# Last expert's rows added to x by 0/1 products instead of a scatter, and a fifth weight chunk kept early

## The edit

- The last expert's rows are no longer scattered. ScalarE and VectorE scale its down product out of PSUM into `y_rows` (96 x 1024), VectorE makes a 0/1 matrix `last_tok` (96 x 512) of slot against token, and TensorE adds their product to x's sum in PSUM, two products for each of four tiles.
- x is loaded back when the scatter of the expert ahead of the last has landed.
- The dummy products between the bias products go. The two products of the second block's bias by distance move between the last expert's first two down chunks.
- The last transposed activation goes to a buffer of its own (`glu`), and no longer waits until `act_t` is read.
- A fifth chunk (the last down chunk of expert 18) is loaded early and kept. Its slot lies over `gain`, so the loads of the final norm's and the second block's first gain move behind the last scatter.

```diff
-        ring = at("ring", 0, [P, RING + KEEP, CW])
+        ring = at("ring", 0, [P, RING + KEEP + 1, CW])
...
                 if c == 3:
+                    moe_load(sp, NE - 2 - REST, KT + 3, RING + KEEP)
                     for t in range(T):
                         sp.wait_ge(row_tile[t], 32)
...
-            turn(na * 12, e, e + 2, e + 2)
+            turn(na * 12, e, e + 2, e + 2, (7,))
...
-            sp.wait_ge(m_scat, n1 * 48 + 64)
+            sp.wait_ge(m_scat, n1 * 48 + 16)
...
-            load_gain(4, [(n_h, NS["xattn"] + T)])
-            load_gain(5, [(n_h, NS["ffn"] + T)])
             pool.dma_start(oh_b[:, :], A["onehot"]).then_inc(rel_dma, 16)
+            pool.dma_start(row_of[:, :], A["const"][:, C_ALL:]).then_inc(rel_dma, 16)
...
+        def last_block(g, j):
+            return ps[QUAD * j:QUAD * j + QUAD, g // 2, QF * (g % 2):QF * (g % 2) + QF]
...
-            scatter(pool, n1, n1 * 2 + 1, idx[1])
+            load_gain(4, [])
+            load_gain(5, [])
...
             act.wait_ge(m_used, n1 * 12 + 12)
-            y_evacuate(n1 * 48 + 16, n1 + 2, slot_s[:, 1, :], 5)
+            act.wait_ge(m_idx, n1 + 2)
+            for g in range(GROUPS):
+                for j in range(2):
+                    i = act.activation(y_rows[QUAD * g:QUAD * g + QUAD, QF * j:QF * j + QF], last_block(g, j), ACT.Copy,
+                                       scale=slot_s[QUAD * j:QUAD * j + QUAD, 1, g:g + 1])
+            i.then_inc(m_y, 1)
...
-            dve.wait_ge(m_scat, n1 * 48 + 64)
+            for t in range(T):
+                i = dve.tensor_scalar(last_tok[:, t * P:(t + 1) * P], row_of[0:CAP, :], 4.0 * P * t, last_row1[:, 0:1],
+                                      ALU.add, ALU.is_equal)
...
+            for g in range(GROUPS):
+                for j in range(2, 4):
+                    i = dve.tensor_scalar(y_rows[QUAD * g:QUAD * g + QUAD, QF * j:QF * j + QF], last_block(g, j),
+                                          slot_s[QUAD * j:QUAD * j + QUAD, 1, g:g + 1], None, ALU.mult)
...
-            act_transpose(0, 8)
             with dve.Fori(0, n1) as i:
+                act_transpose(i, i * 12 + 8)
...
-                act_transpose(i + 1, i * 12 + 20)
+            act_transpose(n1, None, glu)
...
-            for t in (3, 0, 1, 2):
-                if t == 3:
-                    pe.wait_ge(m_y, n1 + 1)
-                if t == 0:
-                    pe.wait_ge(m_y, n1 + 2)
-                    pe.wait_ge(rel_fs, 2)
-                if t != 3:
-                    keep_warm(pe, 0, 1)
...
+            for t in (0, 1, 3):
+                down_bias(t)
+            pe.wait_ge(last_sel, 3)
+            pe.wait_ge(m_y, n1 + 2)
+            def last_rows(t):
+                final_part(t, last_tok[:, t * P:(t + 1) * P], y_rows, CAP)
+
+            last_rows(0)
+            last_rows(1)
+            down_bias(2)
             for t in range(T):
                 pe.wait_ge(row_tile[t], 48)
-                for n in range(2):
-                    last = mm(bd_banks(t)[:, n, :], ident, x[:, t, 512 * n:512 * n + 512], start=False, stop=True,
-                              skip_group_check=True)
-                last.then_inc(bd_done, 1)
+                final_part(t, ident, x[:, t, :], P, stop=True).then_inc(bd_done, 1)
+                if t < 2:
+                    last_rows(t + 2)
...
             for c in range(4):
-                down_chunk(c, 8 + c, n1 * 16 + 16, 5)
-            pe.wait_ge(rel_dma, 32)
-            pe.matmul(ps[0:DH, 0, :], rel_w[:, :], oh_b[:, 0:512], start=True, stop=True)
-            pe.matmul(ps[0:DH, 1, 0:SPAN - 512], rel_w[:, :], oh_b[:, 512:SPAN], start=True, stop=True).then_inc(rel_f, 1)
-            keep_warm(pe, 2, 1)
+                down_chunk(c, 8 + c, n1 * 16 + 16, 0, glu)
+                if c == 0:
+                    pe.wait_ge(rel_dma, 48)
+                    pe.matmul(ps[0:DH, 2, :], rel_w[:, :], oh_b[:, 0:512], start=True, stop=True)
+                    pe.matmul(ps[0:DH, 5, 0:SPAN - 512], rel_w[:, :], oh_b[:, 512:SPAN], start=True, stop=True).then_inc(rel_f, 1)
```

More of the change, by code:

```diff
@@ L58, in shape_constants @@
     p = np.arange(P)
-    c = np.zeros((P, C_ALL), np.float32)
+    c = np.zeros((P, C_ALL + P), np.float32)
     c[:, C_IDENT:C_IDENT + P] = np.eye(P)
@@ L79, in shape_constants @@
     c[:, C_EXP:C_EXP + NE] = np.arange(NE)
-    c[:, C_EYE:] = n[None, :] % NE == p[:, None] % NE
+    c[:, C_ALL:] = 4 * np.arange(P)[None, :] + p[:, None] // QUAD
+    c[:, C_EYE:C_EYE + MAXB + 1] = n[None, :] % NE == p[:, None] % NE
     s = np.arange(SEQ)
@@ L192, in program @@
         sel_w = at("sel_w", K(30.25), [P, T, CAP])
+        y_rows = at("y_rows", K(31.75), [CAP, D])
+        last_tok = at("last_tok", K(43), [CAP, SEQ])
+        last_row = at("last_row", K(45.25), [P, GROUPS])
+        last_row1 = at("last_row1", K(45.375), [CAP, 1])
         one = at("one", K(30.25), [P, T, CAP])
         h_first = at("h_first", K(12), [P, 2, D])
+        row_of = at("row_of", K(11.5), [P, P])
         xe_first = at("xe_first", K(21), [P, GROUPS, QF])
@@ L336, in program @@
         b_in, b_top, b_left = sem("bias_loaded"), sem("bias_bf16_part"), sem("bias_remainder")
-        m_raw = [sem(f"m_chunk_loaded{i}") for i in range(RING + KEEP)]
+        m_raw = [sem(f"m_chunk_loaded{i}") for i in range(RING + KEEP + 1)]
         m_used = sem("m_chunk_used")
@@ L344, in program @@
         m_one, m_rows = sem("m_first_selection"), sem("m_first_rows")
-        m_y, m_scat, xg_zero, held = (sem(s) for s in ("m_y", "m_scattered", "xg_zero", "m_held"))
+        m_y, m_scat, last_sel, held = (sem(s) for s in ("m_y", "m_scattered", "xg_zero_then_last_rows", "m_held"))
         x_set = sem("x_rows_set")
@@ L595, in m_slot @@
         def m_slot(s):
-            return ring[:, (2, 0, 1, 5, 8, 3, 6, 4, 7, 11, 12, 13, 14, 9, 10, 15)[s], :]
+            return ring[:, (2, 0, 1, 5, 8, 3, 6, 4, 7, 11, 12, 13, 14, 9, 10, 15, 16)[s], :]
         def moe_load(sp, e, j, q):
@@ L617, in moe_loads, with turn @@
             na = sp.value_load(n_blk[0:1, 1:2], min_val=NE - 2 - REST, max_val=MAXB - 2 - REST)
-            def turn(used, e_now, e_next, e_after):
+            def turn(used, e_now, e_next, e_after, skipped=()):
                 for q in range(RING):
+                    if q in skipped:
+                        continue
                     sp.wait_ge(m_used, used + (q + 1))
@@ L702, in gpsimd_program @@
             pool.dma_start(rows[:, :], A["rows"].to_broadcast([P, R_ALL])).then_inc(rows_in, 16)
-            pool.dma_start(const[:, P:], A["const"][:, P:]).then_inc(rows_in, 16)
+            pool.dma_start(const[:, P:], A["const"][:, P:C_ALL]).then_inc(rows_in, 16)
             for t in range(MT):
@@ L738, in gpsimd_program @@
                 pool.wait_ge(row_tile[t], 32)
-            moe_moves(pool)
+            moe_moves(pool, load_gain)
             def final_rstd(t):
@@ L751, in gpsimd_program @@
             pool.dma_start(f_dram, f_sb[:, :]).then_inc(rel_dma, 16)
-            pool.wait_ge(rel_dma, 48)
+            pool.wait_ge(rel_dma, 64)
             pool.wait_ge(n_tr, NS["norm1"] + T)
@@ L822, in scatter, with moe_moves @@
                                         oob_is_err=False, compute_op=ALU.add).then_inc(m_scat, 16)
-        def moe_moves(pool):
+        def last_block(g, j):
+            return ps[QUAD * j:QUAD * j + QUAD, g // 2, QF * (g % 2):QF * (g % 2) + QF]
+        def moe_moves(pool, load_gain):
             pool.wait_ge(r_lgT, T)
-            pool.memset(xg[:, :, :], 0.0).then_inc(xg_zero, 1)
-            pool.wait_ge(xg_zero, 1)
+            pool.memset(xg[:, :, :], 0.0).then_inc(last_sel, 1)
+            pool.wait_ge(last_sel, 1)
             pool.wait_ge(m_scat, 16)
@@ L989, in scalar_program @@
             moe_scalar(act)
-            act.wait_ge(rel_f, 1)
-            copy(f_sb[:, 0:512], ps[0:DH, 0, :]).then_inc(rel_fs, 1)
-            copy(f_sb[:, 512:SPAN], ps[0:DH, 1, 0:SPAN - 512]).then_inc(rel_fs, 1)
             act.wait_ge(lam_s, 1)
@@ L1023, in scalar_program @@
                         evacuated(act, SB, g)
-                    act.wait_ge(rel_dma, 48)
+                    act.wait_ge(rel_dma, 64)
                     act.activation(sqj[:, :, :, :], dqk[:, :, :, :], ACT.Square).then_inc(hn_sq, 1)
@@ L1207, in moe_scalar @@
                 y_evacuate(i * 48 + 16, i + 3, slot_w)
+            act.wait_ge(rel_f, 1)
+            act.activation(f_sb[:, 0:512], ps[0:DH, 2, :], ACT.Copy).then_inc(rel_fs, 1)
+            act.activation(f_sb[:, 512:SPAN], ps[0:DH, 5, 0:SPAN - 512], ACT.Copy).then_inc(rel_fs, 1)
             act.wait_ge(m_used, n1 * 12 + 12)
-            y_evacuate(n1 * 48 + 16, n1 + 2, slot_s[:, 1, :], 5)
+            act.wait_ge(m_idx, n1 + 2)
[4 more added lines that the diff above has]
+            i.then_inc(m_y, 1)
         def f_split_hi(act, q0, used, count, j=None):
@@ L1412, in vector_program @@
```

(79 more changed lines are left out.)

## What the kernel has to compute

```python
# first block: x += mixer, x += cross attention, then
h = rmsnorm(x, norm_ffn)
logits = h @ w_router + b_router                     # 32 experts
top_v, top_i = top_k(logits, 4)
top_w = softmax(top_v)
for e in range(32):                                  # rows: the tokens that chose e
    gu = h[rows] @ w_gate_up[e] + b_gate_up[e]       # 1024 -> 2 x 1024
    gate, up = min(gu[:, :1024], 7), clip(gu[:, 1024:], -7, 7)
    y = ((up + 1) * gate * sigmoid(1.702 * gate)) @ w_down[e] + b_down[e]
    x[rows] += top_w[rows, e] * y
x = rmsnorm(x, norm_final)
# second block
u = rms_norm(x, norm1_w_2)
proj = u @ w_in_2                                    # then attention, w_out_2, dense FFN
```

## Where the time went without the edit

| what | value |
|---|---|
| time, median of 3 runs | 2059.06 us (2055.4 to 2059.21) |
| time of the profiled execution | 2053.45 us |
| its span | 2051.5 us |
| TensorE products (PE) busy | 2028.5 us, 99% |
| VectorE (DVE) / ScalarE (ACT) / GpSimd (POOL) busy | 862.6 / 455.6 / 364.8 us |
| TensorE clock granted | 1.0 of full speed |
| gate/up products of the experts (L2387) | 647.2 us, x5952 |
| down products of the experts (L2401) | 338.0 us, x6144 |
| expert weights in 1 MB chunks | x256 gate/up, x128 down; 20.5 and 21.6 us from issue to landing |

### Profiler output for the unedited kernel

The page is one execution under the profiler, slowest core; times in us unless marked ns, Lnnn a source line. Parts: engine busy times, 40 slices in busy tenths (PEclk is TensorE's granted clock), DMA queues, the critical chain, the costliest instruction groups (busy, mean ns, idle before and its releaser), DMA issues.

```text
span 2051.5 us, 42531 instructions
## 1 busy us (share of the span) xinstructions
PE 2028.5 (99%) x17848; PEld 1225.9 (60%) x17848; DVE 862.6 (42%) x1490; ACT 455.6 (22%) x745; POOL 364.8 (18%) x409
## 2 busy tenths in 40 slices
PE   9999999999999999999999999999999999999999
PEld 6888877344343343343443433446787888888887
DVE  4454435533332343333333323324574753453544
ACT  5151433010010010010000100114455641222211
POOL 2010001122232222223222322232201400000000
PEclk9999999999999999999999999999999999999999
DMA  7334127999999999999999999974121032323221
GB/s 267 103 123 134 62 63 273 415 408 408 409 414 406 408 414 409 408 413 410 404 409 408 413 407 403 415 279 166 62 83 44 1 103 82 102 82 102 101 97 48
DMA packets 141840, 521.05 MB, mean 254 GB/s; under 512 B 16332, under 2 KB 72696, under 8 KB 92528
## 3 DMA queue, kind: packets, MB, share of 16 engines
q1 hardware_dynamic: 121248, 496.20, 61.1%
q0 software_dynamic: 20528, 23.94, 4.9%
HBM read 508.69 MB, written 18.88 MB: 257 GB/s over the span
## 4 chain that ended last, share of the span: by engine, by line
PE 93%; DMA 4%; DVE 1%; ACT 1%; issue 0%; POOL 0%; POOLq 0%; DVEq 0%; ACTq 0%
PE ps L2387 29%; PE ps L2401 15%; PE ps L406 12%; PE ps L407 12%; PE ps L408 12%; DMA ring<-in_w_down 3%; DMA ring<-in_w_gate_up 1%; PE ps L2168 1%; PE ps L512 1%; PE ps L2188 1%; PE ps L2243 1%; PE ps L1978 1%; PE ps L1999 1%; PE ps L2100 1%; PE ps L2116 1%; PE ps L2273 1%
## 5 line engine op out<-in xcount | busy, mean ns | idle before, releaser
L2387 PE MATMUL ps<-ring,xe 128*32 128x512 f32 x5952 | 647.2, 592 | 0.5 <-DMA ring<-in_w_gate_up 0.4
L2387 PEld LDWEIGHTS ps<-ring,xe 128*32 128x32 f32 x5952 | 186.2, 110 | 419.5 <-issue 404.3
L2401 PE MATMUL ps<-ring,act_t 128*32 128x256 f32 x6144 | 338.0, 379 | 2.2 <-DVE act_t L1754 1.2
L2401 PEld LDWEIGHTS ps<-ring,act_t 128*32 128x32 f32 x6144 | 195.8, 110 | 152.0 <-issue 18.0
L406 PE MATMUL ps<-xt_hi,hi 128*128 128x512 f32 x544 | 213.6, 393 | 0.8 <-DVE ff_a L1830 0.8
L408 PE MATMUL ps<-xt_hi,lo 128*128 128x512 f32 x544 | 211.8, 389 | 0.0
L407 PE MATMUL ps<-xt_lo,hi 128*128 128x512 f32 x544 | 211.7, 389 | 0.0
L1187 ACT ACTIVATE glu<-glu 128x768 f32<-128x768 f32 x32 | 27.0, 843 | 627.3 <-DVE glu L1768 627.3
L820 POOL DMA_INDIRECT x_rows<-ye,idx x96 | 153.0, 1594 | 37.4 <-issue 37.4
L1735 DVE COPY idx<-idx 128x3 int32<-128x3 int32 x33 | 5.5, 168 | 344.8 <-DMA x_rows<-ye,idx 343.7
L393 DVE TENSOR_TENSOR lo<-raw,hi 128x2048 fp32r<-128x2048 f32 x44 | 101.3, 2309 | 85.2 <-ACT hi L386 78.2
(11 more groups left out here) (368 smaller groups left out, 2453.3 us busy)
## 6 DMA issues: line engine op xcount, KB each, us to landing
ring<-in_w_gate_up SPq DMA_DIRECT2D x256, 1024.0 KB, 20.5
ring<-in_w_down SPq DMA_DIRECT2D x128, 1024.0 KB, 21.6
raw<-in_w_in SPq DMA_DIRECT2D x20, 1024.0 KB, 6.9
raw<-in_w_gate SPq DMA_DIRECT2D x11, 1024.0 KB, 5.2
raw<-in_w_up SPq DMA_DIRECT2D x11, 1024.0 KB, 5.2
raw<-in_w_down SPq DMA_DIRECT2D x11, 1024.0 KB, 4.7
raw<-in_w_out SPq DMA_DIRECT2D x8, 1024.0 KB, 5.0
raw<-in_w_k SPq DMA_DIRECT2D x4, 1024.0 KB, 5.2
```

The source lines that it names most:

```text
L2387: last = pe.matmul(ps[QUAD * j:QUAD * j + QUAD, bank + g, :], xe[:, g, QUAD * k:QUAD * k + QUAD], w[:, j, :, :], start=k == 0, stop=k == K ...
L2401: last = pe.matmul(y_block(g, j, bank), act_t[:, g, QUAD * (2 * c + h):QUAD * (2 * c + h) + QUAD], w[:, h, QF * j:QF * j + QF], start=c == ...
```

## A guess before measuring

Early in the expert stage it took DMA as saturated (share 1.04, 426 GB/s), TensorE nearly as tight; at the seam, TensorE's own sum. Terms -2.3 and +2.1 us made about zero: 2058.3 us predicted, range 2054.0 to 2062.0.

## Timing with the edit

New time over old: 1.0021, so close to no change.

The changed kernel takes 2061.62 us, median of 20 runs (2057.58 to 2062.53), against 2055.63 us for the kernel before, 20 runs as well. The ratio is 1.0021, 95% interval 1.0014 to 1.0028: slower by 0.21%, about 4.3 us. The medians differ by 6.0 us and the means by 4.5, because the runs of the changed kernel lie in two groups, eight near 2058 and twelve near 2062 us. The profiled execution took 2057.72 us, span 2056.0 us (before 2053.45 and 2051.5).

What follows compares the result with a forecast made beforehand.

Steps and rivals of the forecast that it cites:

- The forecast's own sum, -2.3 + 2.1 on 2059.06: Whole kernel: 2.3 us saved in the expert stage, 2.1 us added at the seam with the second block, about zero.
- 2.3 us of late waits for weights: Late expert stage: next to last down product starts 2.3 us late; the fifth kept chunk removes up to that.
- -2.5 late: Expert stage after expert 18: the fifth kept chunk, 1.05 MB, means 2.5 us less DMA work.
- +2.5 early: Early expert stage, DMA saturated: loading the fifth kept chunk there costs 2.5 us.
- the gains against it: Early expert stage: two gain loads writing 1 MB leave the saturated stretch, so the early part counts as nil.
- The way to slower that it named: Before expert 18: early chunk uncovered, TensorE waits 2.5 us more, late waits stay, 2063.7 us; chance of slower overall 0.15.
- TensorE ran without a break from the last down product to the transposes, so its own sum decides.: Seam: TensorE's added and removed work alone sets the change, net +2.1 us.
- four dummy products counted as a saving of 4.3 us: Seam: four dummies of about 1.1 us each go; with the 1.18 us activation wait, 5.5 us less.
- the forecast's sum of products: Seam, TensorE: 5.5 us less, about 7.6 us more for four pairs of 0/1 products, net +2.1 us.
- x came in time, as forecast: Seam: x arrives some 8 us earlier, but TensorE is not ready for it.

## Review

### Why the prediction was wrong

The forecast was no change (0.63 within 0.2%, at 2058.3 us); measured was 0.21% slower (interval 0.14 to 0.28%), about 4.3 us. That the time of 2061.62 us still lies within the forecast's 2054.0 to 2062.0 is luck: these bounds start from a kernel before of 2059.06 us, the median of three runs, and over 20 runs it took 2055.63. The forecast's own sum, -2.3 + 2.1 on 2059.06, gives 2058.9; the 0.6 us down to 2058.3 have no step.

**Main cause.** Behind the last expert, TensorE waits 3.4 us for `y_rows`, the last expert's weighted rows, which ScalarE and VectorE form, and the clock that it is granted is at half for some 10 us, the wait within them. The stretch from the next to last down product to the next transposes grew by 7.7 us, from 44.2 to 51.9. With VectorE's half of `y_rows` put ahead of its wait for ScalarE's Exp, the stretch took 48.5 us and the kernel was level with the one before (ratio 1.0001, 0.9992 to 1.0011). With two dummy products put back as well it took 47.7 us, at full clock throughout (ratio 1.0008, 0.9998 to 1.0017: the times do not tell these two runs apart).

**The expert stage: the number held, the reason did not.** The forecast took off 2.3 us of late waits for weights, and named the fifth kept chunk. The stage did get shorter by 2.3 us (984.0 to 981.7). But in the changed kernel without the fifth chunk it took 981.8 us; and in the kernel before, with nothing but the two gain loads moved from the time just ahead of the stage to its end, it took 982.3. Each figure is of one trace; five traces with the moved loads and the 0/1 products lie between 981.3 and 981.8. The reading that fits them is that bytes count in a stretch in which the DMA engines are always busy (share 1.01 to 1.04 from 350 us on; the gain loads were issued at 343.4 and 345.8): a chunk loaded early instead of late leaves their sum as it was, and 1 MB of gain loads less does not. The forecast had all three terms, -2.5 late, +2.5 early and the gains against it, and gave the saving to the wrong one. The way to slower that it named, an early chunk that makes TensorE wait while the late waits stay, did not come. The 0.6 us between 982.3 and 981.7 were not traced. Nor is the moved load free: with the gain loads moved alone, x came late to TensorE, and the wait of 1.1 us with 1.4 us of half clock behind it made the seam longer by 2.6 us.

**The step that failed: "TensorE ran without a break from the last down product to the transposes, so its own sum decides."** That was read from the kernel before and carried over to another order of work. The 0/1 products need `y_rows`, so VectorE and ScalarE stand in the chain now, and their queues had to be read. VectorE's share was ready to run when the last down product ended (1369.8) and began at 1376.38. The Trainium skill ("TensorE: Matmul & The Clock Gate", section "Architectural detail: the array is 16× 32×32, not 1× 128×128") says that the queues of ScalarE and VectorE are strict FIFO. The trace agrees: 17.0 us of VectorE's idle time ended with ScalarE's Exp, and the work for `y_rows` stood behind it. Part of that time is a table load of 1.28 us ahead of the Exp. The Trainium skill states the same duration for it ("ScalarE: Activation LUTs", section "What ACT_TABLE_LOAD costs": about 1283 ns). The cost of the wait is 3.4 us: with VectorE's queue reordered it was gone, and the seam shorter by as much.

**The second step that failed: four dummy products counted as a saving of 4.3 us.** They kept the clock. Without them the granted clock fell from 1.00 to 0.50 in the run of bias products (32 rows) or as it ended, in all three traces that lack them (the changed kernel, the same with `y_rows` first, and the same without the fifth chunk); in the run with `y_rows` first it fell with no gap in TensorE's work at all. In all four traces that have two or more (the kernel before, the same with the gain loads moved, and the changed kernel with two dummies put back, alone and with `y_rows` first) it stayed at 1.00 through the bias products. Half the clock cost 3.4 us: the first two pairs of 0/1 products took 7.09 us in the run with `y_rows` first and 3.70 in the run with both edits. Between these two the seam lost only 0.9 us, because the two dummies cost 2.5 us of it (7.84 us for three bias pairs with them, 5.35 without). The same page of the Trainium skill (section "Part 1: The HAM clock gate (the "warmup" mystery)") gives the two levels, 1.2 and 2.4 GHz, and says that the gate is set by how busy the engine has been recently. The granted clock of 0.50 and 1.00 agrees with the levels, but "busy" in the profile's sense was 100% ahead of the fall.

**The rest of the sum.** 47.7 less 2.5 for the two dummies is 45.2 us, 0.9 over before (an estimate: no run had full clock without dummies); the forecast's sum of products gave 2.1, in part because it counted 1.1 us for a dummy that costs 1.25. So 7.7 = 3.4 (wait) + 3.4 (half clock) + 0.9 (more products than were taken away). x came in time, as forecast: it was asked for at 1370.4 instead of 1382.4, 12 us earlier where the forecast had 8, and nobody waited for it. But the scatter that the 0/1 products replace had cost TensorE no wait: in the kernel before, the products that add x start at 1386.12 with no idle time ahead of them. So with both faults mended nothing is gained at the seam, which is still 3.4 us longer than before (47.7 against 44.2), 2.5 of them the dummies.

**Left open.** The runs of the changed kernel lie in two groups, near 2058 and near 2062 us, and the trace is of the lower one; what parts them is not known. That the 32 rows of the bias products, and not something else about them, let the clock fall was not tried with products of another height.

### What to carry to other kernels

When a product takes over what a DMA did, the engines that form its operands enter the critical path: read their queues for waits that stand ahead of that work, however small. Look at what a dummy product does for the clock before counting it as time to be had. In a stretch in which the DMA engines are always busy, count bytes into and out of the stretch; a 1 MB chunk moved from late to early inside it brought 0.1 us here, 1 MB moved out of it 1.7 us. Then look at what stands beside the moved load in its new place.

### What was not expected of the hardware

With VectorE's queue reordered, the granted clock fell to 0.50 while TensorE was busy for 100% of the window and had been through the whole last down product and twelve passes of the bias, without a gap. One dummy product of 1.06 us between each two bias pairs (1.91 us each) kept it at 1.00. With the dummies it still fell behind a wait of 1.8 us that followed the bias products, and in the kernel before with the gain loads moved behind one of 1.1 us. A wait as long as that, 1.18 us for the transposed activations between two whole down products, left it at 1.00 in the kernel before.
